# The V rows of a mixture layer as a stream of their own, half as many beside the token mixer

### What is the reference?

```python
x1 = layer_norm(ALPHA * x + mix, p['ln1_g'], p['ln1_b'])
...
def expert_block(args):                       # peer(x1, p)
    xi, ii, gi = args
    h = jnp.einsum('nhkd,nd->nhk', peer_u[ii], xi)
    a = jax.nn.gelu(h.astype(f32), approximate=False) * gi
    return jnp.einsum('nhk,nhkd->nd', a.astype(x.dtype), peer_v[ii])
...
x2 = layer_norm(ALPHA * x1 + peer(x1, p), p['ln2_g'], p['ln2_b'])
```

### What was edited?

The V rows become one stream over all tiles. A table `ROWS` says which V rows belong to a half step: one per half step (two U rows) in the first 96, then about 2.46 per half step; the stream crosses the borders of tiles and is never closer than 8 slots behind the U rows. So 96 of the first two tiles' 192 V rows fall beside the mixer, and 96 more are gathered and weighed beside tiles 2 to 4. VectorE adds no V row of the first four tiles, only the 4 in the last tile that it has now; the folding of its accumulator into the sum falls away. The gates are formed two groups of four slots behind, the tables of gates and indices have three tiles instead of two, the `final` of a tile comes where the stream has passed its last row, and the ring places are dealt out anew (beside the mixer U: 7, then 6 places before, 10, then 8 after; V: 9, then 6 before, 6, then 4 after; later U: 10 before, 12 after; V: 19 before, 17 after).

```diff
+BEHIND, V_IN_MIXED = 8, 96
+GATE_GROUPS = 2
...
+def v_rows():
+    order = [(t, k) for t in ORDER for k in range(n_slots(t))]
+    steps = [(t, c) for t in ORDER for c in range(n_slots(t) // HALF_STEP)]
+    mixed = sum(n_slots(t) for t in ORDER[:2]) // HALF_STEP
+    rows, ends, done = {}, {}, 0
+    for s, step in enumerate(steps):
+        if s < mixed:
+            upto = V_IN_MIXED * (s + 1) // mixed
+        else:
+            upto = V_IN_MIXED + (len(order) - BEHIND - V_IN_MIXED) * (s + 1 - mixed) // (len(steps) - mixed)
+        upto = max(done, min(upto, HALF_STEP * (s + 1) - BEHIND))
+        rows[step] = order[done:upto]
+        for t, k in rows[step]:
+            if k + 1 == n_slots(t):
+                ends[steps[s + 2]] = t
+        done = upto
+    return rows, order[done:], ends
...
-def rows_on_vector(items):
...
+def rows_on_vector():
+
     ns = n_slots(ORDER[-1])
-    return out | {(ORDER[-1], k) for k in range(ns - LAST_BY_VECTOR + 1, ns, 2)}
+    return {(ORDER[-1], k) for k in range(ns - LAST_BY_VECTOR + 1, ns, 2)}
...
-            for t in ORDER:
-                first, end = slot_base[t], slot_base[t] + n_slots(t)
-                for q in range(first, end):
-                    u_row(q)
-                    if q - V_LAG[t] >= first:
-                        v_row(q - V_LAG[t])
-                for q in range(end - V_LAG[t], end):
-                    v_row(q)
+            for t, c in ROWS:
+                rows = [slot_base[o] + k for o, k in ROWS[t, c]]
+                for i in range(HALF_STEP):
+                    u_row(slot_base[t] + HALF_STEP * c + i)
+                    for q in rows[1:] if i else rows[0:1]:
+                        v_row(q)
+            for o, k in TAIL:
+                v_row(slot_base[o] + k)
...
             def do_peer(t, c):
-                behind = STEP_SLOTS + (t in (2, 3)) * GATE_LAG
-                weigh(t, range(max(0, HALF_STEP * c - behind), max(0, HALF_STEP * c - behind + HALF_STEP)))
...
+                weigh(ROWS[t, c])
```

More of the change, by code:

```diff
@@ L33 @@
 EARLY = 72
[L36 to L40, removed]
+U_PLACES = (list(range(10)), list(range(6)) + [9, 10], list(range(6)) + list(range(9, 15)))
+V_PLACES = (list(range(6)), list(range(4)), list(range(4)) + list(range(6, 19)))
+BEHIND, V_IN_MIXED = 8, 96
+GATE_GROUPS = 2
 LAST_BY_VECTOR = 8
@@ L59 @@
 AHEAD = 2
-AHEAD_PLACES = 7
+AHEAD_PLACES = 4
 _SMALL = [("bu", 4), ("ident", 128), ("fold", 64), ("are", GP), ("aim", GP), ("ldt", GP), ("bb", 2 * GP * GC),
@@ L79, in choices @@
     return CHOICES.get(t, [(0, 4), (4, 8)])
+def v_rows():
[15 more added lines that the diff above has]
+    return rows, order[done:], ends
+ROWS, TAIL, ENDS = v_rows()
 def part_of(t, h):
@@ L134, in schedule @@
             s.append(("peer", t, c))
-            if c == 1 and t != ORDER[0]:
-                s.append(("final", ORDER[0]))
+            if (t, c) in ENDS:
+                s.append(("final", ENDS[t, c]))
             for k in range(HALF_STEP):
@@ L157, in schedule @@
             s.append(("peer", t, c))
-            if c == (3 if t == 2 else 4):
-                s.append(("final", ORDER[ORDER.index(t) - 1]))
+            if (t, c) in ENDS:
+                s.append(("final", ENDS[t, c]))
             if late and c >= 2 and (c < 6 or c % 2 == 0):
@@ L165, in schedule @@
         s.append(("last", t))
-    s.append(("final", ORDER[-1]))
+    s += [("tail",), ("final", ORDER[-1])]
     return s
@@ L185, in half_steps_behind @@
 def half_steps_behind(items, lag):
-    out, held, begun, between = [], [], False, False
+    out, held, begun = [], [], False
     for item in items:
@@ L195, in half_steps_behind @@
                 h[0] -= 1
[L196 to L203, removed]
             while held and held[0][0] <= 0:
@@ L305, in __init__ @@
         self.items = schedule()
-        self.on_vector = rows_on_vector(self.items)
+        self.on_vector = rows_on_vector()
         self.filled, self.drained, self.before, self.bank = {}, {}, {}, {}
@@ L446, in hybrid_step @@
         early_rows = [view(15104 + 1024 * i, DM) for i in range(5)]
-        ring_u = [view(5888 + 1024 * i, DM) for i in range(4)] + early_rows[0:2] + [wring[:, i, :] for i in (0, 1, 2, 3, 6, 7)]
-        ring_v = [view(a, DM) for a in (9984, 20224, 21248, 22272)] + [disc[:, 0:DM], small[:, SM["h0"][0]:SM["h0"][0] + DM]] + \
-                 early_rows[2:5] + [wring[:, 4 + i, :] for i in range(2)] + [view(27008 + 1024 * i, DM) for i in range(4)] + \
+        ring_u = [view(a, DM) for a in (5888, 6912, 7936, 8960, 21248, 22272)] + early_rows[0:3] + [wring[:, i, :] for i in (6, 7, 0, 1, 2, 3)]
+        ring_v = [view(a, DM) for a in (9984, 20224)] + [disc[:, 0:DM], small[:, SM["h0"][0]:SM["h0"][0] + DM]] + \
+                 early_rows[3:5] + [wring[:, 4 + i, :] for i in range(2)] + [view(27008 + 1024 * i, DM) for i in range(4)] + \
                  [xT[:, :, :].rearrange("p a b -> p (a b)")[:, DM * i:DM * i + DM] for i in range(4)] + \
@@ L467, in hybrid_step @@
         posf, ef = view(2944, 2, NH * TOPK), view(3200, 2, NH * TOPK)
-        gts, gtf = view(3456, 2, 128), view(3712, 64)
-        hdot, hact, aact = view(3776, 2, 128), view(4032, 2, 128), view(4288, 2, 128)
+        gts, gtf = view(3456, 3, 128), view(4224, 64)
+        act_of = view(3840, 3, 128)
         i16 = view(4544, 2, NH, TOPK).bitcast(U32)
@@ L472, in hybrid_step @@
         pos2 = view(4928, 2, NH * TOPK).bitcast(U32)
[L473 removed]
+        idx, idxf = view(5184, 3, 128).bitcast(U32), view(5568, 64).bitcast(U32)
         first_banks = ctx.enter_context(nc.psum_tensor("first_banks", [128, 1024], F32))
@@ L534, in hybrid_step @@
         slot_base, by_pe, by_dve, on_dve = {}, [], [], []
+        folded = {t: t < 2 and any(o == t for o, k in plan.on_vector) for t in ORDER}
         for t in ORDER:
@@ L539, in hybrid_step, with __init__ @@
                 by_dve.append(sum(on_dve))
-                by_pe.append(len(on_dve) - by_dve[-1] + min(len(slot_base) - 1, 2))
+                by_pe.append(len(on_dve) - by_dve[-1] + sum(folded[o] for o in ORDER[:len(slot_base) - 1]))
         class Ring:
-            def __init__(self, places):
+            def __init__(self, places, early, mixed):
                 self.place, self.nth, self.before, holds = [], [], [], {}
                 for q in range(len(on_dve)):
-                    part, first = (0, 0) if q < EARLY else (1, EARLY) if q < slot_base[2] else (2, slot_base[2])
+                    part, first = (0, 0) if q < early else (1, early) if q < mixed else (2, mixed)
                     p = places[part][(q - first) % len(places[part])]
@@ L552, in __init__, with rows_by @@
                     holds[p] = q
-        u_at, v_at = Ring(U_PLACES), Ring(V_PLACES)
+        def rows_by(slot):
+            return sum(len(ROWS[t, c]) for t, c in ROWS if slot_base[t] + HALF_STEP * c < slot)
+        EARLY_V = rows_by(EARLY)
+        u_at, v_at = Ring(U_PLACES, EARLY, slot_base[2]), Ring(V_PLACES, EARLY_V, rows_by(slot_base[2]))
         diag_at, diag_before, diag_holds = [], [], {}
@@ L558, in hybrid_step @@
             if not on_dve[q]:
-                first = slot_base[2] - sum(on_dve[:slot_base[2]])
+                first = rows_by(slot_base[2]) - sum(on_dve[:rows_by(slot_base[2])])
                 d = len(diag_at)
@@ L589, in _ @@
                     sp.wait_ge(dots, EARLY)
-                    sp.wait_ge(v_used, by_pe[EARLY - 1])
-                    sp.wait_ge(v_used_d, by_dve[EARLY - 1])
+                    sp.wait_ge(v_used, by_pe[EARLY_V - 1])
+                    sp.wait_ge(v_used_d, by_dve[EARLY_V - 1])
                     sp.dma_start(ln2, io["lnp"].rearrange("p (a b) -> p a b", a=4)[:, 2:4, :]).then_inc(ln2_in, 16)
@@ L657, in place @@
                 t = next(t for t in ORDER[::-1] if slot_base[t] <= q)
-                return t, q - slot_base[t], idxf if t == 0 else idx[:, ORDER.index(t) % 2, :]
+                return t, q - slot_base[t], idxf if t == 0 else idx[:, ORDER.index(t) % 3, :]
             def u_row(q):
@@ L671, in u_row @@
                     pool.wait_ge(dots, u_at.before[q] + 1)
+                elif u_at.place[q] == 9:
+                    pool.wait_ge(filled, plan.filled[plan.last_use[[p for p in pieces if not p[0] and slot_of[p] == 6][-1]]])
                 elif u_at.place[q] == 10:
-                    pool.wait_ge(filled, plan.filled[plan.last_use[[p for p in pieces if not p[0] and slot_of[p] == 6][-1]]])
-                elif u_at.place[q] == 11:
                     pool.wait_ge(filled, plan.filled[("pt", 3, 1, 1)])
@@ L685, in v_row @@
                     pool.wait_ge(filled, plan.filled[("wql", AHEAD - 1)])
-                elif v_at.place[q] in (19, 20):
+                elif v_at.place[q] in (16, 17):
                     pool.wait_ge(filled, plan.filled[("sc", 0, 1, 1)])
-                elif v_at.place[q] == 21:
+                elif v_at.place[q] == 18:
```

(101 more changed lines are left out.)

6 lines of the change are left out of this document (2 added, 4 removed).

### What does the profiler show before the change?

The page is one execution under the profiler, slowest core; times in us unless marked ns, Lnnn a source line. Parts: engine busy times, 40 slices in busy tenths (PEclk is TensorE's granted clock), DMA queues, the critical chain, the costliest instruction groups (busy, mean ns, idle before and its releaser), DMA issues.

```text
span 1932.6 us, 16786 instructions
## 1 busy us (share of the span) xinstructions
PE 1548.3 (80%) x4829; PEld 763.7 (40%) x4829; DVE 1308.2 (68%) x3093; ACT 436.5 (23%) x1034; POOL 1230.4 (64%) x1370
## 2 busy tenths in 40 slices
PE   7998969878998888896389787867878786777776
PEld 5797645445554443351133232322323232222222
DVE  6841358898888877767898777566777536444445
ACT  2343112255433221301121111111212112111111
POOL 0073026676677565667777777777777767777772
PEclk9998979999999898898799989989999998999999
DMA  6363459998999999989999999999999999999996
GB/s 228 113 165 96 131 199 327 391 331 335 346 374 408 357 371 349 382 299 346 398 408 406 409 410 409 409 410 410 409 409 410 409 409 406 409 409 409 410 409 255
DMA packets 186699, 675.08 MB, mean 349 GB/s; under 512 B 20976, under 2 KB 23456, under 8 KB 186192
## 3 DMA queue, kind: packets, MB, share of 16 engines
q0 software_dynamic: 167056, 609.25, 81.4%
q1 hardware_dynamic: 17632, 59.51, 8.7%
q10 hardware_dynamic: 1920, 5.24, 0.7%
HBM read 669.71 MB, written 3.69 MB: 348 GB/s over the span
## 4 chain that ended last, share of the span: by engine, by line
PE 25%; DMA 25%; DVE 20%; POOL 18%; issue 9%; ACT 2%; ACTq 0%; POOLq 0%; DVEq 0%; SPq 0%
DMA region<-in_pu,region 10%; DMA wring<-in_pu,region 8%; PE bank L1022 7%; POOL region L690 5%; POOL wring L677 4%; POOL region L677 4%; DMA region<-in_pv,region 4%; PE bank L917 4%; DVE region L1484 4%; DVE wring L1484 3%; PE first_banks L917 2%; POOL xT L690 1%; PE bank L731 1%; PE bank L955 1%; DMA xT<-in_pv,region 1%
## 5 line engine op out<-in xcount | busy, mean ns | idle before, releaser
L1022 PE MATMUL bank<-region,small 128*128 128x512 f32 (+1 forms) x724 | 358.8, 637 | 107.2 <-ACT small L1775 59.8
L690 POOL DMA_INDIRECT region<-in_pv,region x320 | 325.9, 1018 | 158.0 <-issue 78.0
L1484 DVE CUSTOM_DVE_ANT_0 wring<-wring,first_banks 128x1024 f32<-128x1024 f32 x228 | 275.6, 1219 | 204.6 <-DMA wring<-in_pu,region 203.5
L677 POOL DMA_INDIRECT region<-in_pu,region x298 | 311.5, 1045 | 158.2 <-issue 80.4
L677 POOL DMA_INDIRECT wring<-in_pu,region x278 | 273.3, 983 | 110.5 <-issue 68.2
L1484 DVE CUSTOM_DVE_ANT_0 region<-region,first_banks 128x1024 f32<-128x1024 f32 x156 | 189.1, 1219 | 128.7 <-DMA region<-in_pu,region 127.9
L1022 PEld LDWEIGHTS bank<-region,small 128*128 128x128 f32 (+1 forms) x724 | 134.4, 195 | 315.4 <-issue 221.0
L1022 PE MATMUL bank<-region 128*128 128x512 f32 x364 | 176.2, 620 | 39.6 <-DMA region<-in_pv,region 24.9
L1484 DVE CUSTOM_DVE_ANT_0 region<-region 128x1024 f32<-128x1024 f32 x142 | 171.7, 1225 | 35.8 <-DMA region<-in_pu,region 34.4
L1783 ACT ACTIVATE region<-region 128x4 f32<-128x4 f32 x144 | 29.6, 205 | 723.8 <-DVE region L1484 723.6
L1775 ACT ACTIVATE small<-small,region 128x128 f32<-128x128 f32 (+1 forms) x315 | 101.9, 385 | 239.5 <-DVE region L1453 212.5
(11 more groups left out here) (362 smaller groups left out, 2411.6 us busy)
## 6 DMA issues: line engine op xcount, KB each, us to landing
wring<-in_w SPq DMA_DIRECT2D x100, 512.0 KB, 7.0
region<-in_pv,region POOLq DMA_INDIRECT x320, 11.7
region<-in_pu,region POOLq DMA_INDIRECT x298, 10.6
wring<-in_pu,region POOLq DMA_INDIRECT x278, 14.9
region<-in_w SPq DMA_DIRECT2D x4, 512.0 KB, 5.9
small<-in_small ACTq DMA_DIRECT2D x1, 1669.0 KB, 8.6
xT<-in_xT SPq DMA_DIRECT2D x1, 1536.0 KB, 12.9
region<-in_x SPq DMA_DIRECT2D x3, 512.0 KB, 15.0
```

Source lines behind the costliest of these rows:

```text
L677: pool.indirect_dma_start(ring_u[u_at.place[q]], None, io["pu"], bass.IndirectOffsetOnAxis(ind[:, k:k + 1], 0)).then_inc(g_u[u_at.place[q] ...
L690: pool.indirect_dma_start(ring_v[v_at.place[q]], None, io["pv"], bass.IndirectOffsetOnAxis(ind[:, k:k + 1], 0)).then_inc(g_v[v_at.place[q] ...
L1022: last = mm(bank[6 + hf][0:tn, :], diagonal[diag_at[d]][:, 0:tn], ring_v[v_at.place[q]][:, 512 * hf:512 * hf + 512], start=k == 0, stop=t ...
L1484: V.tensor_tensor_reduce(out=ring_u[u_at.place[q]], in0=ring_u[u_at.place[q]], in1=first_banks[:, :] if t > 1 else x1[t], scale=1.0, scala ...
```

### What were the times without the change?

| | before |
|---|---|
| time, median of 3 | 1941.02 us |
| profiled execution, own time | 1934.44 us |
| its span | 1932.6 us |
| busy TensorE / VectorE / ScalarE / GpSimd | 80% / 68% / 23% / 64% |
| moved by DMA | 675.08 MB, mean 349 GB/s |
| first U gather | 265.3 us |
| tile 2's first dot product | 926.5 us |

### What was predicted before the run?

Transfers bind the last thousand microseconds, TensorE or VectorE each stretch of the mixer stage. Moved rows add 123 us, the stage gives 90 (572 us left): 33 lost, taken as 26 after smoothing, so 1967 us, 1930 to 1995 in 8 of 10.

### What happened to the run time?

New time over old: 1.0347, so slower.

The changed kernel takes 2004.82 us (median of 8 runs, 2004.16 to 2007.65) against 1938.26 us of the kernel before (8 runs with the three above, 1931.71 to 1942.57): a ratio of 1.0347, 95% interval 1.0332 to 1.0362. The profiled execution took 2007.01 us, its span 2003.6 us, 71.0 us more than before (the medians differ by 66.6 us).

A forecast was written before the change was run, and what follows sets the result against it.

The forecast's parts named there:

- Each moved row costs 1.28 us, 123 us in all: In the saturated transfer stream at the kernel's end, 96 V rows moved there cost 1.28 us each, 123 us.
- Transfers stop being the stage's limit: In the mixer stage (265 to 927 us), 182 MB remain, 445 us at 410 GB/s, so transfers no longer limit it.
- The first 200 us of the stage shrink from 200 to 177: Mixer stage up to 465 us: 86 us, then VectorE's 91 us from 365 to 465 us, 177 in place of 200.
- The rest shrinks from 462 to 395: Mixer stage from 465 us: TensorE's 168 us, then 186 us, and about 41 behind; 395 in place of 462.
- The deeper U ring and the V rows' distance smooth 7 us of the loss away: Mixer stage: deeper U ring and V rows far behind the gates smooth 7 us, so 33 us lost become 26.
- The other side: Mixer stage runs at TensorE's 517 us, since V rows no longer wait for gates; kernel 1919 us; chance of faster 0.24.

### Why was the prediction right on the side and wrong in the size?

The main cause of the loss: the 96 V rows that the change takes from beside the mixer cost 123.6 us at the end, in a stream of transfers that was already full at 409 to 410 GB/s, and the mixer stage gave only 52.6 us back, since much of what left it was not what held it. Up to the 57th of the stage's 192 dot products TensorE lost 20 rows and the time stayed (467.3 and 467.4 us); 18 of the 20 fall between 367 and 467 us, where VectorE is busy 93 of 100 us with dot products, softmaxes and top-k in both kernels. Behind that point TensorE leads (busy 369 of 405 us), and its V rows fell only from 72 to 68, while the 62 rows that VectorE had carried went from an engine that is then idle a third of the time. With the same 96 rows, but 45 instead of 28 of them up to the 57th dot product, TensorE had 50 rows instead of 68 in that second part, which fell from 405.2 to 358.0 us, and the kernel took 1974.45 us instead of 2004.82.

- **Each moved row costs 1.28 us, 123 us in all: right.** From tile 2's first dot product to the end took 1006.1 us before and 1129.7 after, 123.6 us more. Putting 88 rows back beside the mixer took 114.0 us off the part behind the stage, 1.30 us each.
- **Transfers stop being the stage's limit: right for the changed kernel.** Their rate in the second part fell from 356 to 305 GB/s. Where VectorE added 29 of the 96 rows, they were the limit again for a while (399 GB/s), and the rows gave 1.1 us each and not the 1.72 us of their TensorE records.
- **The first 200 us of the stage shrink from 200 to 177: wrong, by 23 us.** This is the step that failed worst. The forecast set 86 us for the first hundred, whose working it does not show, and VectorE's 91 us of work for the second, as if a stretch lasted as long as its busier engine works. From 273 to 367 us TensorE is busy 85.0 us before and 85.5 after, of 94; from 367 to 467 us VectorE is busy 92.9 and 93.4, of 100. The work of the busier engine stayed, the idle time beside it stayed too, and with them the time. Some of what TensorE was relieved of there went to its clock: the granted clock (a mean over time at 2.4 and at 1.2 GHz) was 0.96 between 367 and 467 us before and 0.83 after. Two groups of 16 mixer products that began after waits of 6.96 and 3.04 us took 3.57 and 3.12 us; before the change, after waits of 0.74 and 0.18 us, they took 1.93 us each. How many of the 23 us this is was not taken apart.
- **The rest shrinks from 462 to 395: 67 us forecast, 53 measured.** That TensorE's rows lead here was right, though the sum again lets TensorE never wait, and it was idle 36 of 405 us. (One term has a slip: 106 us of mixer and 31 rows at 1.95 us are 166.5 us, not 168.) Left out was the ring of V buffers, cut beside the mixer from 9, then 6 places to 6, then 4. GpSimd issues its gathers in the order of its list, so a V gather that waits for a place holds the U gathers behind it (at 563 us one had waited 4.99 us, and the U gather next in the list, which waited for nothing more, came right behind it); from 467 to 873 us it waited 113 us for places (buffers) that TensorE had yet to free. With two places moved from the ring of the U rows to that of the V rows the kernel took 1989.74 us and this part 15.4 us less, about what the forecast lacked.
- **The deeper U ring and the V rows' distance smooth 7 us of the loss away: not borne out.** No run took this term apart. With the U ring two places shorter and the V ring as much longer, the kernel was 15 us faster, so the deeper U ring was not worth its places.

These misses make up the whole difference: 26 us of loss were forecast; 7 for the smoothing, 23 for the first stretch, 14 for the rest and 0.6 for the moved rows bring it to 71, and the profiled spans differ by 71.0 us. That the ring is the whole of the 14 us was argued from its size alone; that moving two places gives about that much was measured.

The other side, that the stage would run at TensorE's 517 us because the rows no longer wait for gates, did not come: TensorE was busy 523 us (153.09 and 369.42) of the 600 from 273 us to the 192nd dot product, so its work was forecast well, and it was idle 41 us up to the 57th dot product and 36 behind it.

Nor is the move a loss in every setting. With TensorE taking all V rows and 4 V places, 184 rows beside the mixer made 2058.43 us, slower than with 96. The kernel before carried its rows cheaply there because VectorE took 69 of the 192 and the V ring was longer: with 184 rows and 57 of them on VectorE the kernel took 2032.79 us, and with two V places more 1962.39. The last 26 us to the kernel before stay open. Whether the move gains or loses when both VectorE's share and the longer ring are kept, no run shows.

The page "Perfetto Trace Analysis" of the Trainium skill, section "Optimization Strategy", says that a kernel can have several regimes in which the most contended engine changes; this trace agrees, with VectorE busy 93 of 100 us ahead of the 57th dot product and TensorE 369 of 405 behind it. The same section says that a gap which keeps coming back, on the engine that should be saturated, can mean too little room for the next buffers; here two places more cut TensorE's idle time behind the 57th dot product from 36 to 27 us with 96 rows, and from 120 to 66 us with 184.

### What carries over to other kernels?

When work is moved into a stage that is full, its price there is certain; before counting on what the stage it leaves gives back, count for each stretch how many pieces go from the engine that leads it, not how many go from the stage. Busy time of the busier engine is a lower bound of a stretch, and where two engines hand work to and fro the stretch can stay as it was. When an engine is given all of a kind of work, look at the buffers that it has to free: here they were cut, another stream was queued behind them, and two places were worth 15 us with 96 rows and 61 us with 184.

### What was not expected of the hardware?

A V row's four TensorE records take 1.72 us back to back, but 18 rows fewer behind the 57th dot product saved 47 us, 2.6 us each. GpSimd's waits for V places are a likely source of the excess, since gathers of U rows stand behind a V gather that waits; no run took the two apart. Second, two buffers of 0.524 MB, moved from the U rows to the V rows, changed a kernel by 70 us (2032.79 to 1962.39) with each engine's busy time the same to within 11 us in the part that shrank by 61 us. Third, work taken from TensorE did not come back in full as its time: up to the 57th dot product it lost 80 of its records for V rows, which take 0.43 us each back to back, 34 us in all, but its busy time fell by 18 us (170.99 to 153.09), with the granted clock at 0.86 instead of 0.94. A part of that difference is 16 more records of the mixer in the same stretch (430 and 446).
